# A transformer trunk whose first stage takes x with channels on partitions and applies the norm factor after the matmul

### Which function is being tuned?

```python
def rms_norm(x, gain):
    y = xf * lax.rsqrt(jnp.mean(xf * xf, axis=-1, keepdims=True) + NORM_EPS)
    return (y * gain)
def swiglu(u, w_in, w_out):
    gate, up = jnp.split(u @ w_in, 2, axis=-1)
    return (jax.nn.silu(gate) * up) @ w_out
...
        x = x + MACARON_WEIGHT * rms_norm(
            swiglu(rms_norm(x, ffn1_pre_norm[l]), ffn1_w_in[l], ffn1_w_out[l]), ffn1_post_norm[l])
```

### What was edited?

The host also hands over x transposed (`xt`, 8 tiles of 128 channels by 512 tokens). Where layer 0 begins, `uhi` and `ulo` are made from it and the gain alone, without the token factor, and the first group runs in one piece over all 512 tokens (`head_group`). The squares of x and the factor are computed meanwhile; a diagonal matrix of the factors is multiplied by a matrix of ones, which puts each token's factor on all partitions (`rb`). In all eleven groups of this stage, gate and up are multiplied by `rb` on VectorE (`scaled_group_out`). The order of the first transfers changes too. All other stages are as before.

```diff
+        xT = at("xT", [P, KT, SEQ], 44 * kb)
+        rb, diag = at("rb", [P, SEQ], 148 * kb), at("diag", [P, SEQ], 150 * kb)
...
-            sp.dma_start(x[:, 0, :], xin[0]).then_inc(x_in[0].h, 16)
-            sp.dma_start(prm[:, :], par).then_inc(par_in.h, 16)
-            sp.dma_start(x[:, 1, :], xin[1]).then_inc(x_in[1].h, 16)
+            def load_xt(k):
+
+                sp.dma_start(xT[:, k, :], xtin[k]).then_inc(xt_in[k].h, 16)
+
+            sp.dma_start(prm[:, 0:KT], par[:, 0:KT]).then_inc(g0_in.h, 16)
+            load_xt(0)
+            sp.dma_start(raw[:, 0, 0:SEQ], wstream[0][:, 0:SEQ]).then_inc(half_in.h, 16)
+            load_xt(1)
+            sp.dma_start(raw[:, 0, SEQ:2 * SEQ], wstream[0][:, SEQ:2 * SEQ]).then_inc(raw_ready[0].h, 16)
+            sp.dma_start(raw[:, 1, :], wstream[1]).then_inc(raw_ready[1].h, 16)
+            for k in range(2, 6):
+                load_xt(k)
+            sp.dma_start(prm[:, KT:], par[:, KT:]).then_inc(par_in.h, 16)
             sp.dma_start(con[:, 0:P], consts[:, 0:P]).then_inc(id_in.h, 16)
-            for i in range(RAWS):
-                sp.dma_start(raw[:, i, :], wstream[i]).then_inc(raw_ready[i].h, 16)
-            for i in range(2, TT):
+            for k in range(6, KT):
+                load_xt(k)
+            sp.wait_ge(split_done.h, split_done.at(0, 1))
+            sp.dma_start(raw[:, 0, :], wstream[2]).then_inc(raw_ready[2].h, 16)
+            for i in range(TT):
                 sp.dma_start(x[:, i, :], xin[i]).then_inc(x_in[i].h, 16)
             sp.dma_start(con[:, P:NCONST], consts[:, P:NCONST]).then_inc(con_in.h, 16)
-            sp.wait_ge(split_done.h, split_done.at(0, 1))
-            sp.dma_start(raw[:, 0, :], wstream[2]).then_inc(raw_ready[2].h, 16)
...
+            def head_group():
+
+                for s in range(4):
+                    for i in range(2):
+                        k = 2 * s + i
+                        hi_ready = (half_hi.h, 1) if k == 0 else (hi_done.h, hi_done.at(0, s + 1))
+                        lo_ready = (half_lo.h, 1) if k == 0 else (split_done.h, split_done.at(0, s + 1))
+                        w = [slice((4 * i + m) * P, (4 * i + m + 1) * P) for m in range(4)]
+                        pe.wait_ge(*hi_ready)
+                        pe.wait_ge(u_hi.h, u_hi.at(0, 2 * (k + 1) - 16))
+                        for m in range(4):
+                            pe.matmul(bank(m), whi[:, s, w[m]], uhi[:, k, :], start=k == 0, stop=False)
+                        pe.wait_ge(u_lo.h, u_lo.at(0, 2 * (k + 1) - 16))
+                        for m in range(4):
+                            pe.matmul(bank(m), whi[:, s, w[m]], ulo[:, k, :], start=False, stop=False)
+                        pe.wait_ge(*lo_ready)
+                        for m in range(4):
+                            last = pe.matmul(bank(m), wlo[:, s, w[m]], uhi[:, k, :], start=False, stop=k == KT - 1)
+                            if i:
+                                last.then_inc(gemm_done.h, 1)
+                        if k == KT - 2:
+                            pe.wait_ge(diag_done.h, 1)
+                            pe.wait_ge(con_in.h, 16)
+                            for t in range(TT):
+                                last = pe.matmul(bank(4, t * P, P), ones, diag[:, t * P:(t + 1) * P], start=True, stop=True)
+                            last.then_inc(rb_made.h, 1)
+                pe.wait_ge(rb_out.h, 1)
...
-                first_group(L, 2 * f, CHUNK_A[f])
+                if (L, f) == (0, 0):
+                    head_group()
+                else:
+                    first_group(L, 2 * f, CHUNK_A[f])
...
-            turn_tile(0, 0, 0)
-            turn_tile(0, 0, 1)
...
+            def scaled_group_out(it):
+
+                for i in range(2):
+                    act.wait_ge(tile_read.h, tile_read.at(0, it * 4 + (i + 1)))
+                    act.activation(tmp[:, 4 + i, :], tmp[:, i, :], ACT.Tanh, scale=0.5).then_inc(ff_tanh.h, 1)
...
+                    if s == 3 and (L, f) == (0, 0):
+                        act.wait_ge(rb_made.h, 1)
+                        act.activation(rb[:, :], bank(4), ACT.Copy).then_inc(rb_out.h, 1)
...
-                act.wait_ge(raw_ready[q].h, 16)
                 if q >= RAWS:
                     act.wait_ge(split_done.h, split_done.at(0, q - RAWS + 1))
-                act.activation(whi[:, q, :], raw[:, q % RAWS, :], ACT.Copy).then_inc(hi_done.h, 1)
-
+                if q == 0:
+                    act.wait_ge(half_in.h, 16)
+                    act.activation(whi[:, 0, 0:SEQ], raw[:, 0, 0:SEQ], ACT.Copy).then_inc(half_hi.h, 1)
+                    head_u(1)
+                act.wait_ge(raw_ready[q].h, 16)
+                lo = SEQ if q == 0 else 0
+                act.activation(whi[:, q, lo:], raw[:, q % RAWS, lo:], ACT.Copy).then_inc(hi_done.h, 1)
+
+            def head_u(k):
+
+                act.wait_ge(xt_in[k].h, 16)
+                act.activation(uhi[:, k, :], xT[:, k, :], ACT.Copy, scale=stage_gain(0, 0, k)).then_inc(u_hi.h, 2)
+
+            act.wait_ge(prepared.h, 1)
+            act.activation(es[:, 0:4], half[:, 0:4], ACT.Tanh)
+            act.wait_ge(g0_in.h, 16)
+            head_u(0)
+            first_split(0)
+            first_split(1)
+            for k in range(2, 6):
+                head_u(k)
+            first_split(2)
+            for k in range(6, KT):
+                head_u(k)
             act.wait_ge(par_in.h, 16)
             x_square(0, 0, 0)
             x_square(0, 0, 1)
-            x_scale(0, 0, 0)
-            first_split(0)
-            x_scale(0, 0, 1)
-            u_round(0, 0, 0)
-            first_split(1)
+            first_split(3)
             x_square(0, 0, 2)
-            first_split(2)
             x_square(0, 0, 3)
-            x_scale(0, 0, 2)
-            first_split(3)
-            x_scale(0, 0, 3)
-            u_round(0, 0, 1)
+            act.wait_ge(id_in.h, 16)
+            for t in range(TT):
+                act.wait_ge(rx_done.h, rx_done.at(0, t + 1 - 4))
+                last = act.activation(diag[:, t * P:(t + 1) * P], ident, ACT.Copy, scale=rx[:, t:t + 1])
+            last.then_inc(diag_done.h, 1)
...
+            def scaled_group_out(it, odd):
+
+                for i in range(2):
+                    dve.wait_ge(gemm_done.h, gemm_done.at(0, it * 16 + (12 + 2 * i + 1)))
+                    dve.tensor_tensor(tmp[:, i, :], bank(4 * odd + 2 * i), rb[:, :], ALU.mult).then_inc(tile_read.h, 1)
+                for i in range(2):
+                    dve.wait_ge(ff_tanh.h, ff_tanh.at(0, it * 2 + (i + 1)))
+                    dve.scalar_tensor_tensor(tmp[:, i, :], tmp[:, 4 + i, :], 1.0, tmp[:, i, :], ALU.add, ALU.mult).then_inc(silu_scaled.h, 1)
+                    dve.wait_ge(silu_scaled.h, it * 2 + (i + 1))
+                    dve.wait_ge(gemm_done.h, gemm_done.at(0, it * 16 + (12 + 2 * i + 2)))
+                    dve.tensor_tensor(tmp[:, 2 + i, :], tmp[:, i, :], bank(4 * odd + 2 * i + 1), ALU.mult).then_inc(tile_read.h, 1)
+                for i in range(2):
+                    dve.wait_ge(tile_read.h, tile_read.at(0, it * 4 + (i + 3)))
+                    dve.tensor_tensor(tmp[:, 2 + i, :], tmp[:, 2 + i, :], rb[:, :], ALU.mult).then_inc(h_scaled.h, 1)
...
+            def head_rest(k):
+
+                dve.wait_ge(u_hi.h, u_hi.at(0, 2 * (k + 1) - 16))
+                dve.scalar_tensor_tensor(ulo[:, k, :], xT[:, k, :], stage_gain(0, 0, k), uhi[:, k, :].bitcast(f32), ALU.mult,
+                                         ALU.subtract).then_inc(u_lo.h, 2)
+
+            dve.wait_ge(g0_in.h, 16)
+            head_rest(0)
+            dve.wait_ge(half_hi.h, 1)
+            dve.tensor_tensor(wlo[:, 0, 0:SEQ], raw[:, 0, 0:SEQ], whi[:, 0, 0:SEQ].bitcast(f32), ALU.subtract).then_inc(half_lo.h, 1)
+            head_rest(1)
+            dve.wait_ge(hi_done.h, hi_done.at(0, 1))
+            dve.tensor_tensor(wlo[:, 0, SEQ:], raw[:, 0, SEQ:], whi[:, 0, SEQ:].bitcast(f32), ALU.subtract).then_inc(split_done.h, 1)
+            split(0, 1, 1)
+            for k in range(2, 6):
+                head_rest(k)
+            split(0, 2, 2)
+            for k in range(6, KT):
+                head_rest(k)
             x_mean(0, 0, 0)
             x_mean(0, 0, 1)
-            split(0, 0, 0)
-            u_rest(0, 0, 0)
-            split(0, 1, 1)
+            split(0, 3, 3)
             x_mean(0, 0, 2)
-            split(0, 2, 2)
             x_mean(0, 0, 3)
-            split(0, 3, 3)
-            u_rest(0, 0, 1)
...
+            pool.wait_ge(x_in[TT - 1].h, 16)
             load_gain(0, 0)
...
+    xt = _np.ascontiguousarray(a["x"][0].T.reshape(KT, P, SEQ))
```

More of the change, by code:

```diff
@@ L209, in at, with trunk @@
         return layer * self.per + (n + self.grant)
-def trunk(nc, wstream, xin, par, gpost, consts, rope, out):
+def trunk(nc, wstream, xin, xtin, par, gpost, consts, rope, out):
     f32, f32r = mybir.dt.float32, mybir.dt.float32r
@@ L316, in trunk @@
```

(77 more changed lines are left out.)

### Where does the old version spend its time?

How to read it: one execution, slowest core, us unless ns; L and a number is a source line. 1 busy time by engine, 2 the same in 40 slices (tenths; PEclk the granted TensorE clock), 3 DMA queues, 4 the chain that set the end, 5 groups by cost and what they waited for, 6 DMA issues and landing times. The chain is left out here.

```text
span 2227.4 us, 28889 instructions
## 1 busy us (share of the span) xinstructions
PE 2199.8 (99%) x11292; PEld 1842.5 (83%) x11292; DVE 1013.8 (46%) x1438; ACT 841.5 (38%) x1491; POOL 74.7 (3%) x104
## 2 busy tenths in 40 slices
PE   7999999999999999999999999999999999999998
PEld 7888888888788888888888888887888888888887
DVE  4434324595536544342253433246954455344323
ACT  5323214656542533231252322156555425333211
POOL 0000000011000100000000000010100001000000
PEclk9999999999999999999999999999999999999999
DMA  4232222332223232223232232223322233322232
GB/s 164 95 101 93 99 95 83 126 84 76 67 76 139 90 111 95 94 94 104 78 113 95 94 104 94 95 76 133 83 68 67 85 142 97 103 95 94 96 102 77
DMA packets 71126, 215.83 MB, mean 97 GB/s; under 512 B 18928, under 2 KB 19440, under 8 KB 70256
## 3 DMA queue, kind: packets, MB, share of 16 engines
q1 hardware_dynamic: 69008, 201.82, 27.3%
q0 software_dynamic: 2016, 12.58, 1.6%
HBM read 206.77 MB, written 7.60 MB: 96 GB/s over the span
## 5 line engine op out<-in xcount | busy, mean ns | idle before, releaser
L1285 DVE TENSOR_TENSOR wlo<-raw,whi 128x1024 fp32r<-128x1024 f32 (+1 forms) x376 | 459.9, 1224 | 892.3 <-ACT whi L906 883.3
L520 PE MATMUL ps<-uhi,whi 128*128 128x512 f32 (+1 forms) x2208 | 826.8, 374 | 5.6 <-DVE ulo L1327 2.0
L522 PE MATMUL ps<-uhi,wlo 128*128 128x512 f32 (+1 forms) x2208 | 818.6, 371 | 0.0
L521 PE MATMUL ps<-ulo,whi 128*128 128x512 f32 (+1 forms) x2208 | 818.6, 371 | 0.0
L906 ACT ACTIVATE whi<-raw 128x1024 fp32r<-128x1024 f32 (+1 forms) x372 | 390.9, 1051 | 930.9 <-PE ps L522 549.0
L520 PEld LDWEIGHTS ps<-uhi,whi 128*128 128x128 f32 x2208 | 416.0, 188 | 80.0 <-issue 6.0
L522 PEld LDWEIGHTS ps<-uhi,wlo 128*128 128x128 f32 x2208 | 415.8, 188 | 71.7
L521 PEld LDWEIGHTS ps<-ulo,whi 128*128 128x128 f32 x2208 | 416.1, 188 | 69.4
L567 PE MATMUL ps<-whi,hhi 128*128 128x512 f32 x704 | 274.4, 390 | 0.0
L569 PE MATMUL ps<-whi,hlo 128*128 128x512 f32 x704 | 274.0, 389 | 0.0
L568 PE MATMUL ps<-wlo,hhi 128*128 128x512 f32 x704 | 273.9, 389 | 0.0
(11 more groups left out here) (213 smaller groups left out, 1548.2 us busy)
## 6 DMA issues: line engine op xcount, KB each, us to landing
raw<-in_wstream_dram SPq DMA_DIRECT2D x368, 512.0 KB, 3.4
x_home<-x POOLq DMA_DIRECT2D x4, 1024.0 KB, 4.4
x<-x_home POOLq DMA_DIRECT2D x2, 2048.0 KB, 8.5
gain<-in_gp_dram POOLq DMA_DIRECT2D x6, 512.0 KB, 6.2
x<-in_x_dram SPq DMA_DIRECT2D x4, 512.0 KB, 8.1
raw<-in_wstream_dram SPq DMA_DIRECT2D x8, 256.0 KB, 3.7
out_dram<-x SPq DMA_DIRECT2D x8, 256.0 KB, 2.0
rcs<-in_rope_dram POOLq DMA_DIRECT2D x2, 512.0 KB, 3.7
```

The costliest lines, as they stand in the source:

```text
L520: pe.matmul(o, lh, bhi, start=first, stop=False)
L521: pe.matmul(o, lh, blo, start=False, stop=False)
L522: return pe.matmul(o, ll, bhi, start=False, stop=last)
L1285: dve.tensor_tensor(wlo[:, s, 0:cols], raw[:, s % RAWS, 0:cols], whi[:, s, 0:cols].bitcast(f32), ALU.subtract) \
```

### How long did it take before?

| what | before |
|---|---|
| median of 3 runs | 2229.74 us (2229.63 to 2230.46) |
| profiled execution, its span | 2229.16 us, 2227.4 us |
| TensorE busy | 2199.8 us, 99% |
| VectorE, ScalarE, GpSimd busy | 1013.8 us 46%, 841.5 us 38%, 74.7 us 3% |
| mean transfer rate | 97 GB/s over the span |

### What was expected?

TensorE, busy 99% of the span, bounds the kernel. A start near 6 us, 21.8 us of matmuls and a 2 to 3 us stop put the group's end at 31 us, 11.5 earlier: 2218.3 us, range 2215.0 to 2222.5.

### Did it help?

The edit hardly moved the run time (-0.30%).

| kernel | median, us | range, us | runs | against before (95% interval) |
|---|---|---|---|---|
| before | 2229.90 | 2229.14 to 2232.23 | 8 | |
| changed | 2223.56 | 2221.97 to 2225.24 | 8 | 0.9970 (0.9961 to 0.9978) |

The change makes the kernel 6.3 us (0.3%) faster, and the interval leaves out 1; 11.5 us were forecast. The profiled execution took 2222.54 us, with a span of 2220.7 us. VectorE's busy time rose from 1013.8 to 1039.6 us; TensorE's fell from 2199.8 to 2195.2.

The account below looks back on a forecast made before the run.

Parts of the forecast that it names:

- an end of the first weight group at 31 us: First weight group on TensorE: ends at 31 us instead of 42.48, 11.5 us earlier; the loop is paced from there.
- The start of TensorE near 6 us, when its operands are ready: Head of the kernel: x tile 0 and half of chunk 0 land near 4 to 5 us, first matmul near 6.
- 96 matmuls at 0.23 us, 21.8 us in all: First weight group: 192 matmuls over 256 columns become 96 over 512, 21.8 us against about 23.1.
- A stop of 2 to 3 us for x, its squares and the diagonal matrices: Before the last eighth of the first group: TensorE idles 2 to 3 us, as the ones matmuls wait for these.
- From the end of the group on the loop is paced by TensorE, as before: After the first weight group: TensorE paces the loop, so what counts is when that group ends.
- Four more multiplications per group stay hidden on VectorE: Eleven groups: four more multiplications of 0.69 us each, about 2.8 us per 21.8 us group, should stay hidden.
- The way to 2248 us: Eleven groups: multiplications hold TensorE's banks, costing 30 us less the gain, about 2248 us; chance of slower 0.03.

### Why was the prediction right in its direction and wrong in its size?

The forecast was 2218.3 us, 11.5 us faster, by an end of the first weight group at 31 us instead of 42.48. The time was 2223.56 us and the group ended at 36.35. **The main cause of the smaller gain is the unchanged wait of TensorE for the identity matrix**: its 64 KB landed at 12.15 us, and TensorE stood still until then, with its first operands ready at 5.7. With this wait alone moved behind the group, TensorE started at 5.61 and the kernel took 2218.74 us; with the wait kept and that transfer issued second instead of twelfth, it took 2218.97 us. Either gives back 4.6 to 4.8 of the 5.3 us that were missing.

- **The start of TensorE near 6 us, when its operands are ready: this step failed.** The operands were ready as forecast, but the prediction read the first matmul's wait from what it computes with, and not from all waits that stand ahead of it in TensorE's stream. The change removed the transposes of the first two x tiles, which read the identity, and left the wait ahead of them. Start 12.15 instead of 6: 6.15 us late.
- **96 matmuls at 0.23 us, 21.8 us in all:** right for all but the first (the product is 22.1; 21.8 goes with the measured 0.227). The first eight took 3.33 us to issue instead of 1.82, so 1.5 us are added; with matmuls put ahead of them on TensorE the slowness went away and the group ended 1.3 us earlier.
- **A stop of 2 to 3 us for x, its squares and the diagonal matrices:** it did not happen. The transfers were sized rightly (chunk 3 was there for ScalarE at 22.3 us, forecast 22, and the diagonals were done at 26.9), but TensorE, late by its start, came to the ones matmuls at 32.7. With the wait moved behind the group it came at 27.3 and stopped for 0.2 us. Start and matmuls make 27.8 us, so the forecast of 31 holds 3.2 us for this stop. The ones matmuls themselves had no term of their own; they took 0.8 us (32.73 to 33.53), and the four matmuls behind them 0.1 us more than usual.
- These add up: 6.15 + 1.5 + 0.9 - 3.2 is 5.35 us, by which the group ended later than forecast.
- **From the end of the group on the loop is paced by TensorE, as before:** right. The rest of the span took 2184.9 us before and 2184.4 in the changed kernel.
- **Four more multiplications per group stay hidden on VectorE:** right. VectorE's busy time rose by 26 us, and with these multiplications left out the kernel took 2224.89 us, no less than the changed kernel. The way to 2248 us, in which they hold back TensorE's banks, was not taken: in all eleven groups TensorE's only listed wait is the one at the start.

The changed kernel with the wait moved lies close to the forecast, at 2218.74 us, but that is in part luck, as the reason is not the one that the forecast gave: the slow first twelve matmuls cost 2.6 us there (5.29 instead of 2.72), about what the stop was thought to cost.

### What carries over to other kernels?

When work is taken off the head of an engine's stream, read every wait that stays in front of the next instruction: one that was free behind a slower wait becomes the start of the kernel. A transfer's place in the order of issue is part of such a change: 64 KB took 6.0 us to land when issued twelfth, while 2.3 MB moved (6.0 us at 383 GB/s), and 2.7 us when issued second. And a start brought forward is worth only what the first work then finds: here an engine at half its rate for some microseconds, and a later operand just in time.

### What did the hardware show that was not expected?

TensorE, having done nothing since the start of the program, issued its first 512-column matmuls every 0.43 to 0.47 us and later ones every 0.227. Counted at one column per clock, 512 columns in 0.43 us are 1.2 GHz, and in 0.227 us 2.26 GHz, near the level of 2.4. The slow spacing lasted from 12.15 to about 15.2 us in the changed kernel, from 5.61 to 10.9 with the wait moved behind the group, and from 12.66 to about 18.3 with the factor left out. The clock records of the packed traces begin there, with a rise to the full clock at 15.17, 10.97 and 18.31 us; with small matmuls put ahead it stands among these, at 6.64. The granted clock of the windows does not show what lies ahead of the first record; for the changed kernel:

```profile
12.20:14.00 1.80, 1.80 (x4) 1.44 (x5) 1.35 (x3) 0.00 (x0) 0.00 (x0) 1.00 1.04 405
```

The column, third from the end, says 1.00 while four matmuls are issued in 1.88 us, so at the head of this program the spacing of the matmuls has to be read, and not the column. In the kernel before, transposes ran on TensorE from 10.87 us, one every 0.21 us (at 26 to 27 us one every 0.11), its first clock record is at 14.64 us, and the first weight matmuls at 16.33 went at full rate: the removed transposes had taken the slow stretch unseen.

The Trainium skill, page "TensorE: Matmul & The Clock Gate", section "What's actually happening", says that "the default state is throttled, and activity releases the throttle". The runs agree: with 36 small matmuls ahead, the first eight matmuls were issued every 0.26 and then 0.23 us, without them every 0.47 and then 0.36.
